# VectorE evictions moved ahead of the scores beside three attentions, and ScalarE's order at the end of a mixing block changed, in a three-layer transformer forward pass

## The diff under test

In `dve_attend` a second hook, `ahead`, is called between a unit's reciprocals and the scores of the next unit; the evictions of finished blocks in the third attention of the first block and in the attentions of both later layers now go there, and the splits stay in the hook behind the scores. At the end of the last layer's mixing block, ScalarE evicts the gate columns (`evict(8, 56, ...)`) before the first gelu and not two splits and a copy behind it, and splits chunk 58 ahead of that eviction; VectorE splits chunk 58 ahead of the product with the gelu.

```diff
--- before.py
+++ after.py
@@ -545,7 +545,7 @@
                     act.wait_ge(at_pv, n0 + j + 1)
                     nc.scalar.activation(u.out[0], ps[:, bank(T, "bo", g), 0:TOK], ACT.Copy).then_inc(at_ohi, 1)
 
-        def dve_attend(dve, us, n0, g0, T, chain, between=None):
+        def dve_attend(dve, us, n0, g0, T, chain, between=None, ahead=None):
             ends = [j for j, u in enumerate(us) if u.last]
             for i in range(len(us) + out_lag(T)):
                 j = i - 2
@@ -563,6 +563,8 @@
                         chain(m)
                         m = nc.vector.tensor_tensor(rec, rec, u.gate, ALU.mult)
                     m.then_inc(at_r, 1)
+                if ahead is not None:
+                    ahead(i)
                 j = i - 1
                 if 0 <= j < len(us):
                     u, n = us[j], n0 + j
@@ -1770,13 +1772,12 @@
             nc.scalar.activation(mul, mul, ACT.Sqrt, scale=-1.0).then_inc(lru_a, 1)
             splits(53, 57)
             turned(T_CD + 5, qrT)
-            splits(57, 58)
+            splits(57, 59)
+            evict(8, 56, lambda tt: zx[:, tt, 0:BW])
             turned(T_CD + 6, gy[0], ACT.Gelu_apprx_tanh)
-            splits(58, 59)
+            splits(59, 60)
             act.wait_ge(lru_v, 4)
             nc.scalar.activation(mh[0][:, 8:12, :], xc[:, 0:4, :], ACT.Copy).then_inc(lru_a, 1)
-            splits(59, 60)
-            evict(8, 56, lambda tt: zx[:, tt, 0:BW])
             for n in range(4):
                 splits(60 + n, 61 + n)
                 evict(9 + n, 57 + n, lambda tt: zkv[:, tt, BW * n:BW * (n + 1)], "rkv", row0=R_CD if n == 3 else None)
@@ -1905,14 +1906,16 @@
                 else:
                     nc.vector.tensor_tensor(mix[n], mix[n], acc(1), ALU.mult).then_inc(acc_free, 1)
 
-            def merge_amid(i):
+            def merge_ended(i):
                 done, before = amid(AMID_C, i - 1), amid(AMID_C, i - 2) if i > 0 else 0
                 for n in range(2):
                     if before < 12 * n + 12 <= done:
                         branch_block(n)
+
+            def merge_amid(i):
                 split_lo(dve, Q_M, range(SPLIT if i == 0 else split_to(AMID_C, i - 1), split_to(AMID_C, i)))
 
-            dve_attend(dve, uc, N_C, G_C, TA, chain, merge_amid)
+            dve_attend(dve, uc, N_C, G_C, TA, chain, merge_amid, merge_ended)
             split_lo(dve, Q_M, range(split_to(AMID_C, len(uc) + 3), 36))
             for n in (2, 3):
                 split_lo(dve, Q_M, range(36 if n == 2 else 12 * n + 6, 12 * n + 16))
@@ -2187,7 +2190,7 @@
                 nc.vector.reciprocal(ST["rstd"], ST["root"]).then_inc(norm_v, 1)
 
             def mixer_out(q, o, u, r, us, n, g, parts):
-                def out_amid(i):
+                def out_ended(i):
 
                     done = amid(AMID_OUT, i - 1)
                     if i > 0 and done % 4 == 0 and done > amid(AMID_OUT, i - 2):
@@ -2200,9 +2203,12 @@
                         else:
                             dve.wait_ge(chunk_used, 8 * q + o + done)
                             nc.vector.tensor_copy(to, acc(0)).then_inc(acc_free, 1)
+
+                def out_amid(i):
                     split_lo(dve, q, range(o + (SPLIT if i == 0 else split_to(AMID_OUT, i - 1)), o + split_to(AMID_OUT, i)))
 
-                dve_attend(dve, us, n, g, TD, chain, out_amid)
+                dve_attend(dve, us, n, g, TD, chain, out_amid, out_ended)
+                out_ended(HEADS + 4)
                 out_amid(HEADS + 4)
                 at = split_to(AMID_OUT, HEADS + 4)
                 for b, end in enumerate(OUT_ENDS[:3]):
@@ -2376,12 +2382,13 @@
                 if n == 5:
                     taken(T_CD + 5)
             chain(i)
+            splits(58, 59)
             taken(T_CD + 6)
             nc.vector.tensor_tensor(xc[:, 0:4, :], xc[:, 0:4, :], gy[0], ALU.mult).then_inc(lru_v, 1)
-            splits(58, 59)
+            splits(59, 60)
             dve.wait_ge(lru_a, 8)
             nc.vector.tensor_tensor(mh[1][:, 8:12, :], xc[:, 0:4, :], mh[0][:, 8:12, :].bitcast(F32), ALU.subtract).then_inc(lru_v, 1)
-            splits(59, 62)
+            splits(60, 62)
             dve.wait_ge(thi_done, T_CD + 8)
             dve.sem_inc(lhs_ready, 1)
             nc.vector.tensor_tensor(xc[:, 4:8, :], xc[:, 4:8, :], gy[1], ALU.mult).then_inc(lru_v, 1)
```

## The computation

```python
def first_block(x, ...):                        # o_c: attention c, beside the first branch products
    y = jnp.einsum('bsmc,mcd->bsmd', branches, w_branch[layer])
    gate = jax.nn.sigmoid(merge_gate.reshape(b, s, N_BRANCHES, D_MODEL))
    x = x + jnp.sum(gate * y, axis=2) @ w_out[layer]
...
def mixer_ab(h, w_in, pool_w, pool_b, pool_scale, w_out):
    ...
    return jnp.concatenate([a_out, b_out], axis=-1) @ w_out

def rg_lru_branch(x_in, y_in, ...):
    ...
    _, h = lax.associative_scan(combine, (a, bterm), axis=1)
    return h.astype(x_in.dtype) * jax.nn.gelu(y_in, approximate=True)

def mla_attention(c_q, c_kv, k_rope_in, ...):
    kv = (rms_norm_2(c_kv, kv_norm_g) @ w_kv_up).reshape(Bsz, T, C_HEADS, QK_NOPE + V_HEAD)
    ...

def mixer_cd(h, positions, w_in, ...):
    z = h @ w_in
    c_q, c_kv, k_rope, x_lru, y_gate = jnp.split(z, cuts, axis=-1)
    c_out = mla_attention(c_q, c_kv, k_rope, positions, q_norm_g, w_q_up, kv_norm_g, w_kv_up)
    d_out = rg_lru_branch(x_lru, y_gate, conv_w, conv_b, wa, ba, wx, bx, lam)
    return jnp.concatenate([c_out, d_out], axis=-1) @ w_out
```

## The kernel as it stood

| | |
|---|---|
| median of three runs | 3301.69 us (3299.92 to 3302.66) |
| profiled execution, its own time | 3299.02 us |
| its span | 3297.2 us |
| TensorE (PE) busy | 3271.3 us, 99% |
| VectorE (DVE) busy | 1902.4 us, 58% |
| ScalarE (ACT) busy | 1618.4 us, 49% |
| granted TensorE clock over the span | 0.999 |
| chain that ended last | PE 96%, DVE 2%, ACT 1%, DMA 1% |

### Profiler output for the unedited kernel

The page is one execution under the profiler, slowest core; times in us unless marked ns, Lnnn a source line. Parts: engine busy times, 40 slices in busy tenths (PEclk is TensorE's granted clock), DMA queues, the critical chain, the costliest instruction groups (busy, mean ns, idle before and its releaser), DMA issues.

```text
span 3297.2 us, 40529 instructions
## 1 busy us (share of the span) xinstructions
PE 3271.3 (99%) x15370; PEld 2724.9 (83%) x15370; DVE 1902.4 (58%) x2400; ACT 1618.4 (49%) x2308; POOL 181.4 (6%) x194
## 2 busy tenths in 40 slices
PE   9999999999999999999999999999999999999999
PEld 7888888888888888888978888888888878888887
DVE  6566555555554545455565675655665757664655
ACT  6555543444543444344444465545555746553553
POOL 0022200100000000001000200000010020000000
PEclk9999999999999999999999999999999999999999
DMA  7845666666666666665656566666656546666665
GB/s 249 243 128 154 173 184 192 192 186 201 183 189 191 187 191 187 193 185 175 197 157 192 165 189 188 187 191 186 185 181 193 164 140 193 184 187 193 185 184 159
DMA packets 323911, 608.64 MB, mean 185 GB/s; under 512 B 19468, under 2 KB 46424, under 8 KB 323120
## 3 DMA queue, kind: packets, MB, share of 16 engines
q1 hardware_dynamic: 320256, 594.05, 60.3%
q0 software_dynamic: 3504, 12.52, 1.4%
HBM read 603.22 MB, written 3.28 MB: 184 GB/s over the span
## 4 chain that ended last, share of the span: by engine, by line
PE 96%; DVE 2%; ACT 1%; DMA 1%; issue 0%; POOL 0%; SPq 0%; DVEq 0%; ACTq 0%
PE ps L310 28%; PE ps L312 28%; PE ps L311 28%; PE ps L382 2%; PE ps L328 2%; PE ps L330 1%; PE ps L329 1%; PE ps L485 1%; PE ps L509 1%; DVE w_lo L296 1%; DMA raw<-w_in 1%; PE ps L474 0%; ACT w_hi L285 0%; PE ps L511 0%; PE ps L1219 0%; PE ps L487 0%
## 5 line engine op out<-in xcount | busy, mean ns | idle before, releaser
L296 DVE TENSOR_TENSOR w_lo<-raw,w_hi 128x1024 fp32r<-128x1024 f32 (+3 forms) x1138 | 1367.3, 1239 | 752.1 <-ACT w_hi L285 734.8
L285 ACT ACTIVATE w_hi<-raw 128x1024 fp32r<-128x1024 f32 (+3 forms) x1138 | 1143.8, 1044 | 655.9 <-DMA raw<-w_mlp_out 127.8
L310 PE MATMUL ps<-w_hi,l_hi 128*128 128x512 f32 (+3 forms) x2732 | 1060.2, 388 | 3.7 <-DVE w_lo L296 3.0
L312 PE MATMUL ps<-w_hi,l_lo 128*128 128x512 f32 (+3 forms) x2732 | 1049.7, 384 | 0.0
L311 PE MATMUL ps<-w_lo,l_hi 128*128 128x512 f32 (+3 forms) x2732 | 1048.7, 384 | 0.0
L310 PEld LDWEIGHTS ps<-w_hi,l_hi 128*128 128x128 f32 x2732 | 513.1, 188 | 103.7 <-DVE w_lo L296 4.4
L312 PEld LDWEIGHTS ps<-w_hi,l_lo 128*128 128x128 f32 x2732 | 512.8, 188 | 101.0
L311 PEld LDWEIGHTS ps<-w_lo,l_hi 128*128 128x128 f32 x2732 | 513.3, 188 | 95.7
L310 PE MATMUL ps<-w_hi,m_hi 128*128 128x512 f32 (+1 forms) x1476 | 573.4, 388 | 2.9 <-ACT main L1395 2.9
L312 PE MATMUL ps<-w_hi,m_lo 128*128 128x512 f32 (+1 forms) x1476 | 570.1, 386 | 0.0
L311 PE MATMUL ps<-w_lo,m_hi 128*128 128x512 f32 (+1 forms) x1476 | 569.8, 386 | 0.0
(11 more groups left out here) (339 smaller groups left out, 1995.1 us busy)
## 6 DMA issues: line engine op xcount, KB each, us to landing
raw<-ffn_up SPq DMA_DIRECT2D x256, 512.0 KB, 3.8
raw<-w_in SPq DMA_DIRECT2D x176, 512.0 KB, 3.7
raw<-w_mlp_in SPq DMA_DIRECT2D x128, 512.0 KB, 3.8
raw<-w_mlp_out SPq DMA_DIRECT2D x128, 512.0 KB, 3.9
raw<-ffn_down SPq DMA_DIRECT2D x128, 512.0 KB, 3.9
raw<-ab_w_in SPq DMA_DIRECT2D x64, 512.0 KB, 3.6
raw<-w_branch SPq DMA_DIRECT2D x48, 512.0 KB, 3.9
raw<-cd_w_in SPq DMA_DIRECT2D x40, 512.0 KB, 3.8
```

The lines of the kernel that those rows point to most:

```text
L285: nc.scalar.activation(w_hi[:, k % RING, 0:n], raw[:, k % RING, 0:n], ACT.Copy).then_inc(hi_done, 1)
L296: nc.vector.tensor_tensor(w_lo[:, k % RING, 0:n], raw[:, k % RING, 0:n], w_hi[:, k % RING, 0:n].bitcast(F32), ALU.subtract).then_inc(lo_do ...
L310: nc.tensor.matmul(o, xh, hi[:, j, :], start=first and j == 0, stop=False)
L312: m = nc.tensor.matmul(o, xl, hi[:, j, :], start=False, stop=last and j == len(kts) - 1)
```

## A guess before measuring

TensorE, busy 99% of the span, sets the time. Attentions 5 us and the mixing block's end net 3 us sum to 8 us; a little off for small new waits gives 3294.2 us, range 3291.0 to 3298.5.

## On the chip

Run time stayed within half a per cent, down by 0.2%.

| | before | with the change |
|---|---|---|
| median | 3300.26 us (3298.04 to 3304.53, 13 runs) | 3294.12 us (3290.58 to 3297.7, 13 runs) |
| ratio to before, 95% interval | | 0.998 (0.9972 to 0.9988) |
| span of the profiled execution | 3297.2 us | 3290.0 us |
| TensorE busy | 3271.3 us | 3269.6 us |

The medians are 6.1 us apart, and the interval of the ratio is worth 4.0 to 9.2 us. (The kernel before was timed ten times more here; its median of three had been 3301.69 us.) The change is faster, and by about 0.2%.

The account below looks back on a forecast made before the run.

Parts of the forecast that it names:

- the block to be evicted is complete before the next scores: Attentions: the finished block is complete before the next unit's scores, so its two copies can run ahead of them.
- the two copies fit into VectorE's idle time: Attentions: the two copies, at most 1.4 us, fit into the 2.49 us VectorE idles for the next unit's scores.
- all five waits go: Attentions: TensorE's five waits for VectorE's copies vanish, 4.3 us, plus a few tenths of refilling after each, 5 us together.
- The step on the idle time: Attentions: VectorE idles 2.49 us before the scores, enough for both copies, at most 1.4 us.
- TensorE's wait of 2.9 us for them goes: End of second mixing block: gate columns evicted first free the bank in time, removing TensorE's 2.9 us wait.
- 1.3 us of half clock behind it go too: End of second mixing block: matmuls after the wait cost 0.43 us instead of 0.23, some 1.3 us more, also saved.
- 1.2 us come back: End of second mixing block: new waits on later kv evictions return 1.2 us of 4.2 us, net 3 us.
- Nothing behind eats the gain: Behind both changed places: no slack on TensorE that would eat the gain; the sum is 8 us before a small deduction.
- a gain above 0.2%: Whole kernel: faster by over 0.2%, below 3295.1 us, chance 0.6; within 0.2% 0.37, slower 0.03.
- The way to the other side: Both places: late gelu, kv evictions and delayed softmax cost some 7 us against 5 gained, 3304 us; slower, chance 0.03.
- VectorE, held at the evictions, delays the softmax: Part of the slower case: VectorE held at the evictions delays the softmax; included in its some 7 us cost.
- the later gelu makes TensorE wait at every kv eviction: Mixing block's end, slower case: late gelu delays kv evictions and splits; TensorE waits for each, matmuls at 0.43 us.

## Afterwards

### Why the prediction was right, and which of its terms were mis-sized

**The main cause.** The change made the kernel faster, 3294.12 us against 3300.26 us (ratio 0.998, 0.9972 to 0.9988), above all because TensorE no longer waits for VectorE's evictions beside the attentions. With only the evictions beside the three attentions moved ahead of the scores, the kernel took 3294.24 us against 3302.03 us (ratio 0.9979, 0.997 to 0.9989), and its trace gains 1.16, 1.18, 1.18, 1.06 and 1.04 us at the five evictions, 5.6 us in all. With the reordered end of the last layer's mixing block alone the time was not measurably different (3299.88 us against 3302.03 us, ratio 0.9997, 0.9988 to 1.0007); what that part gives is read from traces.

**The attentions.** The prediction said that the block to be evicted is complete before the next scores, that the two copies fit into VectorE's idle time, and that all five waits go, for 5 us. The waits went, and gave 5.6 us. Each wait of 0.8 to 0.9 us was worth 1.0 to 1.2 us from start to start, because a recorded wait counts from the end of the predecessor's record, and a matmul's record normally begins before its predecessor's ends: the first matmul behind the wait came 1.04 to 1.19 us after the start of its predecessor where it now comes 0.03 us after it, and its own successor follows at nearly the same distance in both kernels (0.34 and 0.31 to 0.32 us). The step on the idle time held in one later layer only. In the last layer the copies left 1.30 us of the 2.49 us idle. In the first later layer VectorE had idled only 1.12 and 0.98 us before the scores, less than the 1.2 us of the two copies, and they left nothing; the prediction had read one layer and spoken for both. It did no harm: the scores there came at most 0.1 us later against TensorE, and all its waits for the copies went too.

**The end of the mixing block.** The prediction said that with the gate columns evicted ahead of the gelu TensorE's wait of 2.9 us for them goes, 1.3 us of half clock behind it go too, 1.2 us come back, 3 us net. The wait went, 3.1 us from start to start in the traces of the two kernels. Two terms were mis-sized.
- What comes back is 2.1 us, not 1.2: 1.3 us at the next kv eviction and 0.75 us at the last one. The table load of 1.28 us, which had lain in idle time, now stands between the eviction and the gelu; with the gelu put ahead of the eviction the first of the two losses falls to 0.2 us and the kernel takes 3292.24 us against 3302.03 us (ratio 0.997, 0.9958 to 0.9983). The second loss stays at 0.7 us in either order: the last kv eviction comes at the end of a stretch in which ScalarE, with the gelu first, works without a break. The prediction saw the table load, but its 1.2 us for all that comes back is less than this one load. The Trainium skill (ScalarE: Activation LUTs, "What ACT_TABLE_LOAD costs") states about 1283 ns for the load, and the trace agrees with 1.28 us. It adds a drain of about 1380 ns, for 2.66 us together; here the eviction ended at 2611.53 us, the load began at 2611.54 us and the gelu at 2612.84 us, so the drain does not show, and the measurement decides.
- The half clock was taken as a fixed price of the wait. It is not fixed: in four profiled executions with the same wait of 2.91 us (two of the kernel before, two with only the attentions changed), the granted clock behind it stayed full once, fell to half for a short stretch once (1.4 us lost; granted clock 0.54 over 3.5 us), and for a longer one twice (2.8 us lost; 0.72 over 12 us). In the four profiles of kernels without this wait it was 1.00 there each time. The two long falls came on another chip than the profile that stayed at full clock, so the choice between chip and single execution is open. The prediction had one trace to read, and it was the middle case. The Trainium skill (TensorE: Matmul & The Clock Gate, "Part 1: The HAM clock gate") says that the same kernel shows a different number of slow matmuls at its start from one run to another. Behind this wait, in mid-kernel, the two profiles of each kernel differ in the same way.

So this part is worth 3.1 us for the wait, less 2.1 us given back, plus 0 to 2.8 us of clock: 1 to 4 us. Against the first profile of the kernel before it was 2.5 us. The timed medians are too coarse to confirm either figure.

**Nothing behind eats the gain.** The prediction said so, and the traces bear it out: over the 1400 us between the first block's attention and the first later layer, and the 700 us from there to the end of the mixing block, the two traces keep their distance within 0.1 us. TensorE, 99% busy, passed on here what it saved.

**The sum.** The forecast was 3294.2 us from a median of 3301.69 us, 7.5 us less. By the traces it is 5.6 us and 1 to 4 us, 6.6 to 9.6 us; the medians differ by 6.1 us (4.0 to 9.2 by the interval). That the measured 3294.12 us lies within 0.1 us of the forecast is luck: the median of the kernel before came out 1.4 us lower with more runs, and the attentions gave 0.6 us more than forecast where the mixing block gave 0.5 us less in the same pair of traces. The measured ratio of 0.998 stands right on the border of 0.2%, so the forecast of a gain above 0.2% with a chance of 0.6 was neither confirmed nor refuted.

**The way to the other side.** The prediction feared that VectorE, held at the evictions, delays the softmax, and that the later gelu makes TensorE wait at every kv eviction. The second is real but small: TensorE waits at two kv evictions, its matmuls stay at full clock, and it loses 2.1 us against 3.1 us saved. For the first, extra work of 2.3 us behind the first eviction cost 0.7 us in one layer and nothing in the other, and 5.8 us behind the second cost waits of 5.2 and 3.7 us and a half clock on top. The two copies, at 1.2 us, cost nothing in either layer, though in the first they used all of the idle time. In the trace with the extra work, what TensorE waited for was the copy that empties the one PSUM bank for the turned weights, behind the scores.

### What to carry to other kernels

In a software pipeline, put an eviction at the point where its data is complete and not behind work that waits for something later; the idle time before that work pays for it, as long as the eviction is not much longer than it. Check this in each stage that shares the code, as the idle time left behind the copies was 1.30 us in one layer and none in another. When an instruction moves on an engine that switches function tables, look where the table load goes with it: here a load of 1.28 us moved from idle time to the path and took back 1.1 us of the 3.1 us saved.

### What the runs showed that was not expected

The same wait of 2.91 us was followed by full clock in one profile and by half clock in three, for stretches that cost 1.4, 2.8 and 2.8 us. A part of a difference between two single traces can be that, and a second profile of the same kernel shows it. The opening 362 us, with no instruction changed in any kernel, differed by up to 6.1 us between eight profiles (from 1.6 us faster to 4.5 us slower than the first), as much as the whole effect of the change.
